# Undivided softmax weights, and the inverse sums spread over rows by TensorE

## The chip, the cores and the metric

One core of one Trainium2 chip runs the whole program. The metric is the device time of one execution in microseconds; the kernel before takes 2547.81 us (median of 3 runs, 2543.52 to 2549.69). Its profiled execution took 2541.02 us.

## What is computed

The program has two parts. The first is a mixer block (long convolution, Fourier mixing, a gated recurrent memory, and a mixture of 16 experts), which the change does not touch. The second is a stack of four transformer layers on 256 tokens of width 1024, each with attention, a residual and layer norm, and a gated feed-forward net. Attention has 16 heads of 64 dimensions and comes in three kinds: layers 0 and 3 use a sliding window with few key and value heads and a learned sink per head (kind 0); layer 1 uses three groups with different dilations, merged by their softmax denominators (kind 1); layer 2 uses causal blocks (kind 2). Where the change acts, all of them compute this:

```python
m = s.max(-1)
p = jnp.exp(s - m[..., None])
l = p.sum(-1)                      # kind 0 adds exp(sink - m)
o = jnp.einsum('bnhgqk,bnkhd->bnqhgd', p, vb) / l[...]
return o.reshape(B, S, nq) @ w_o
```

Everything is held to fp32 accuracy: a large product is done as three products of high and low parts (high times high, high times low, low times high).

## The kernel before

The five engines' programs are written out by hand; each engine works through its own list in order, and semaphores tie the lists together. Weights stream through SyncE's queue into a ring of 12 units (chunks of four units, 2 MB each). ScalarE casts each unit to its high part (split_to, L988) and VectorE makes the low part (L1361), up to eight units ahead of TensorE.

**Attention** goes by quads of four heads, four quads to a layer, q from q0 to q0 + 3. For a quad TensorE projects values, keys and queries (project_values, project), ScalarE takes the result out of PSUM (take) and VectorE rotates keys and queries (rotate). TensorE multiplies queries and keys (score), VectorE scales and masks the scores and finds the maxima (mask), and ScalarE makes exponents with their row sums (exponents, semaphore exped, once for each pair of heads). VectorE inverts the sums (shares, L1821, semaphore recip), and GpSimd multiplies each row of exponents by its inverse sum (weigh, L333, semaphore weighed).

**weighted_values** on TensorE turns the weights (turn_weights: transposes into the two PSUM banks pm[0] and pm[1], L846 to L848), ScalarE copies them out (weights_out, L1263), and gather multiplies them with the values. The gather's result is feature-major, 64 rows per head, 256 token columns for each of two pairs, in one of two PSUM banks pg that the projections use in turn too. When the quad is done (o_done), ScalarE casts the high part (oth, L1265) and VectorE subtracts it for the low part (low_output, otl, L1828). The output projection wo_part multiplies both with its weights.

**What sets the order around the change.** In layers 0 and 3 TensorE scores quads 0 to 2 between projections, does weighted_values of quad 0, the score of quad 3, weighted_values of quad 1, eight instructions for the bias (four products with ones), half of the output projection, weighted_values of quad 2, a part of the projection, weighted_values of quad 3, and the rest. ScalarE's list in these layers has weights_out of quad 0, exponents of quad 2, weights_out of quad 1, exponents of quad 3, and so on. VectorE's list has low_output of quad 0 ahead of the mask of quad 3. In layer 1 the weighted values of quads 0 to 2 stand between projections of later quads; in layer 2 those of quads 0 and 1 do, and quad 2's comes ahead of quad 3's score. In all layers the last quad's weighted values stand inside the output projection. A bank of pg is taken again only when a semaphore says that its last user's readers are through; for a quad's output this is otl_out.

Of the kernel before, what the change touches and what calls it, by code (L numbers as in the profile page):

```python
# [18 lines left out]
F32 = mybir.dt.float32  # L19
# [6 lines left out]
P = 128  # L26
# [80 lines left out]
def build_program(nc, a, out):  # L107
# [7 lines left out]
    with ExitStack() as ctx:  # L115
# [3 lines left out]
        def pb(name, shape):  # L119
            return ctx.enter_context(nc.psum_tensor(name, shape, F32))  # L120

        def alias(name, shape, base, offset, dt=F32R):

            return nc.alloc_sbuf_tensor_at(name, shape, dt, offset=base + 4 * offset)
# [44 lines left out]

        pg = [pb(f"pg{i}", [P, 512]) for i in range(2)]  # L170
        pd = pb("pd", [P, 4, 512])
        pm = [pb(f"pm{i}", [P, 512]) for i in range(2)]


        g_sig = ar[:, 0:6144].rearrange("p (m t) -> p m t", t=T)
# [54 lines left out]
        hid = alias("hid", [P, 2, 2, 2, T], rs_at, 0)  # L230
        otl = alias("otl", [P, KT, T], rs_at, 0)
        oth = alias("oth", [P, KT, T], ar_at, 14360)

        def scores(q, t):

# [13 lines left out]
        def pg_of(part, q, g):  # L249
            return pg[BANK[part, q, g] % 2]  # L250
# [20 lines left out]
        def S(name):  # L271
            if name not in sems:
                sems[name] = ctx.enter_context(nc.semaphore(name))
            return sems[name]
# [47 lines left out]

        @block.gpsimd
        def _(gp):
            def weigh(q):

                b = q % 3
                for p in range(2):
                    gp.wait_ge(S("recip"), 2 * q + p + 1)
                    for t in range(TT):  # L330
                        n = GROUPS[KINDS[q // 4]] * P * (t + 1)
                        w = scores(q, t)[:, 2 * p:2 * p + 2, 0:n]
                        last = gp.tensor_tensor(w, w, smx[:, b, 2, t, 2 * p:2 * p + 2].unsqueeze(2).to_broadcast([P, 2, n]),  # L333
                                                ALU.mult)
                    last.then_inc(S("weighed"), 1)

            def attention(layer):

                kind, q0 = KINDS[layer], 4 * layer
                for i in range(3):  # L340
                    weigh(q0 + i)
                if kind == 0:
                    gp.wait_ge(S("bo_used"), layer // 3 + 1)
                    gp.dma_start(gb[:, 0, :], row_of(f"ln_g{2 * layer}")).then_inc(S("gains_landed"), 16)
                weigh(q0 + 3)

            gp.memset(ones[:, :], 1.0)
            gp.memset(mean_w[:, :], 1.0 / D)
            gp.memset(zp[:, :, :, :], 0.0)
            gp.memset(spare, 1.0)  # L350
            gp.memset(cs, 0.0)
            gp.memset(vx[:, :, :, P:P + 1], 1.0).then_inc(S("constants"), 1)
            for i, name in enumerate(("mod2_b", "mod5_b")):
                gp.dma_start(gb[:, i, :], row_of(name)).then_inc(S("gains_landed"), 16)
            gp.dma_start(cxf, a["cx_tables"]).then_inc(S("cx_tables"), 16)
            gp.wait_ge(S("nrm_var"), 1)
            gp.memset(rs[:, 0:3684], 0.0).then_inc(S("pads_zero"), 1)
            gp.wait_ge(S("smat_used"), 32)
            gp.dma_start(w3, a["hy_w3"]).then_inc(S("w3_landed"), 16)
            gp.wait_ge(S("fn_out"), BT)  # L360
            gp.dma_start(cxf, a["dft_tables"][:, 0:2048]).then_inc(S("dft_landed"), 16)
            gp.dma_start(rs[:, 3584:4096], a["dft_tables"][:, 2048:2560]).then_inc(S("dft_landed"), 16)
            for o in range(2):
                if o:
                    gp.wait_ge(S("hy_energy"), o)
                for s in range(2):
                    gp.dma_start(hdec[:, s, :], a["hy_decay"][o * 1024:(o + 1) * 1024].partition_broadcast(P)
                                 ).then_inc(S("decay_landed"), 16)
            gp.wait_ge(S("hy_back"), 2)
            gp.dma_start(cxf[:, 0:1920], a["masks"]).then_inc(S("masks_landed"), 16)  # L370
            gp.wait_ge(S("hy_z"), 2)
            gp.dma_start(x, a["x"].rearrange("(t p) d -> p t d", p=P)).then_inc(S("x_landed"), 16)
            gp.wait_ge(S("masks_landed"), 16)
            gp.wait_ge(S("x_landed"), 16)
            gp.wait_ge(S("res_out"), 4)
            gp.dma_start(gb[:, 0, :], row_of("norm_f_w")).then_inc(S("gains_landed"), 16)
            for n in range(3, 3 + 2 * LAYERS):
                layer = (n - 3) // 2
                gp.wait_ge(S("x_normed"), 4 * (n - 1))
                if n % 2 and KINDS[layer] == 0:  # L380
                    gp.dma_start(gb[:, 0, :], row_of(f"a_bo{layer // 3}")).then_inc(S("bo_landed"), 16)
                    gp.dma_start(gb[:, 1, :], row_of(f"ln_b{n - 3}")).then_inc(S("gains_landed"), 16)
                else:
                    for i, name in enumerate(("ln_g", "ln_b")):
                        gp.dma_start(gb[:, i, :], row_of(f"{name}{n - 3}")).then_inc(S("gains_landed"), 16)
                if n % 2:
                    attention(layer)
            gp.wait_ge(S("gains_landed"), GAINS[2 + 2 * LAYERS])
# [3 lines left out]
        def _(pe):  # L392
# [439 lines left out]
            def weighted_values(q):  # L832

                kind = KINDS[q // 4]
                G = GROUPS[kind]

                def turn_weights(j):
                    p, g = j // G, j % G
                    step = 2 * PROJ[q] + j
                    if g == 0:  # L840
                        pe.wait_ge(S("weighed"), 2 * q + p + 1)
                    for i in range(2):
                        h = 2 * p + i
                        if step:
                            pe.wait_ge(S("pt_out"), 2 * step - 1 + i)
                        nc.tensor.transpose(pm[i][:, 0:P], scores(q, 0)[:, h, g * P:(g + 1) * P], ident)  # L846
                        nc.tensor.transpose(pm[i][:, P:2 * P], scores(q, 1)[:, h, g * T:g * T + P], ident)
                        nc.tensor.transpose(pm[i][:, 2 * P:3 * P], scores(q, 1)[:, h, g * T + P:(g + 1) * T], ident  # L848
                                            ).then_inc(S("pt_done"), 1)

                def gather(j):
                    p, g = j // G, j % G
                    step = 2 * PROJ[q] + j
                    pe.wait_ge(S("pt_out"), 2 * step + 2)
                    v = values_of(q, g)
                    for s in range(TT):
                        for i in range(2):
                            h = 2 * p + i
                            last = mm(dst[64 * i:64 * i + 64, p * T + s * P:(p + 1) * T], v[:, s, h * HD:(h + 1) * HD],
                                      pt[:, 2 * (step % 2) + i, s * T:T + s * P], g == 0 and s == 0,  # L860
                                      g == G - 1 and s == 1)
                    return last

                turn_weights(0)
                dst = bank("o", q, 0, "otl_out", q + 1)
                for j in range(2 * G):
                    if j + 1 < 2 * G:
                        turn_weights(j + 1)
                    last = gather(j)
                last.then_inc(S("o_done"), 1)  # L870

            for layer, kind in enumerate(KINDS):
                q0 = 4 * layer
# [85 lines left out]
        def _(act):  # L959
# [296 lines left out]
            def weights_out(q):  # L1256

                G = GROUPS[KINDS[q // 4]]
                for j in range(2 * G):
                    step = 2 * PROJ[q] + j  # L1260
                    for i in range(2):
                        act.wait_ge(S("pt_done"), 2 * step + i + 1)
                        nc.scalar.copy(pt[:, 2 * (step % 2) + i, :], pm[i][:, 0:3 * P]).then_inc(S("pt_out"), 1)  # L1263
                act.wait_ge(S("o_done"), q + 1)
                nc.scalar.copy(oth[:, 2 * (q % 4):2 * (q % 4) + 2, :],  # L1265
                               pg_of("o", q, 0)[:, :].rearrange("p (k t) -> p k t", t=T)).then_inc(S("oth_out"), 1)

            for layer, kind in enumerate(KINDS):
                q0 = 4 * layer
# [59 lines left out]
        def _(dve):  # L1329
# [493 lines left out]

            def low_output(q):

                k = 2 * (q % 4)
                dve.wait_ge(S("oth_out"), q + 1)
                V.tensor_tensor(otl[:, k:k + 2, :], pg_of("o", q, 0)[:, :].rearrange("p (k t) -> p k t", t=T),  # L1828
                                oth[:, k:k + 2, :].bitcast(F32), ALU.subtract).then_inc(S("otl_out"), 1)

            dve.wait_ge(S("masks_landed"), 16)
            for layer, kind in enumerate(KINDS):
# [307 lines left out]
```

## Time and profile before

| | |
|---|---|
| median of 3 runs | 2547.81 us |
| profiled execution | 2541.02 us, span 2539.2 us |
| TensorE matmuls busy | 2215.8 us, 87% of the span |
| VectorE, ScalarE busy | 1255.4 us, 898.1 us |
| GpSimd busy | 102.2 us |
| mean granted TensorE clock | 0.923 |

The profile comes from one execution. Busy time is the time in which an engine's own instructions run; the chain is followed back from the last instruction, at each step to what released it. The four attention stages begin at about 1042, 1358, 1884 and 2223 us, and a feed-forward stage follows each.

### The profile page before, as it was taken

The numbers are of one execution on the slowest core, as the hardware profiler recorded it, in microseconds if no ns is written. First come the engines' busy times: TensorE is split into PE (matmuls) and PEld (weight loads), VectorE is DVE, ScalarE is ACT, GpSimd is POOL, SyncE is SP. The second block draws the span as 40 slices with busy tenths as digits, with TensorE's granted clock in tenths as the row PEclk, the third lists the DMA queues.
The fourth block names the chain that finished last, engine by engine and source line by source line (L and its number), as shares of the span: only waits on it lengthen the run. The fifth ranks groups of instructions, "written<-read, shape, count | busy, mean of one in ns | idle before, by whom it ended". The sixth has DMA issues, their size and how long they took to land.

```text
span 2539.2 us, 27840 instructions
## 1 busy us (share of the span) xinstructions
PE 2215.8 (87%) x11534; PEld 1772.8 (70%) x11534; DVE 1255.4 (49%) x1892; ACT 898.1 (35%) x1448; POOL 102.2 (4%) x106
## 2 busy tenths in 40 slices
PE   2779996566879999879998999889999899987998
PEld 0327885534748888757888988768788688776876
DVE  1025702323354454755546777654567644575445
ACT  1010113321033343444433544444436434363432
POOL 0000000000000000020000011300001000010000
PEclk9688997577989999989999999999999899999999
DMA  6702341010334545424454433235543344433452
GB/s 259 316 1 97 135 166 67 9 54 0 109 122 148 192 173 192 150 82 175 169 195 150 167 133 133 100 130 185 181 167 137 145 166 169 163 117 125 166 198 84
DMA packets 30968, 357.22 MB, mean 141 GB/s; under 512 B 3544, under 2 KB 6137, under 8 KB 10170
## 3 DMA queue, kind: packets, MB, share of 16 engines
q1 hardware_dynamic: 23184, 334.51, 35.8%
q0 software_dynamic: 4464, 18.02, 2.1%
q10 hardware_dynamic: 3194, 2.91, 0.3%
q8 instruction: 92, 1.51, 0.2%
q14 instruction: 34, 0.28, 0.0%
HBM read 354.38 MB, written 1.05 MB: 140 GB/s over the span
## 4 chain that ended last, share of the span: by engine, by line
PE 74%; DVE 12%; DMA 6%; ACT 4%; issue 2%; ACTq 1%; POOL 0%; DVEq 0%
PE pg L396 48%; PE pd L396 21%; DMA ring<-in_wstream 6%; PE pm L396 3%; DVE low L1361 2%; ACTq L977 1%; PE pm L704 1%; ACT high L988 1%; DVE small L1586 1%; DVE ar L1795 1%; DVE rs L1622 1%; DVE rs L1621 1%; DVE rs L1582 1%; ACT ar L1252 1%; PE pm L846 0%
## 5 line engine op out<-in xcount | busy, mean ns | idle before, releaser
L1361 DVE TENSOR_TENSOR low<-ring,high 128x1024 fp32r<-128x1024 f32 x512 | 614.8, 1238 | 520.0 <-ACT high L988 519.8
L396 PE MATMUL pg<-high,xs 128*128 128x512 f32 (+1 forms) x2496 | 756.6, 380 | 48.8 <-DVE ar L1724 19.5
L988 ACT CAST high<-ring 128x1024 fp32r<-128x1024 f32 x512 | 515.9, 1049 | 643.6 <-DMA ring<-in_wstream 602.6
L396 PEld LDWEIGHTS pg<-high,xs 128*128 128x128 f32 x2496 | 466.5, 195 | 142.1 <-DVE ar L1724 21.4
L396 PE MATMUL pg<-low,xs 128*128 128x512 f32 (+1 forms) x1248 | 470.9, 377 | 0.0
L396 PE MATMUL pd<-high,hid 128*128 128x512 f32 x960 | 313.5, 397 | 8.0 <-DVE hid L1713 8.0
L396 PEld LDWEIGHTS pg<-low,xs 128*128 128x128 f32 x1248 | 243.4, 195 | 41.8
L396 PE MATMUL pg<-xs,high 128*128 128x256 f32 x1344 | 242.0, 283 | 0.0
L396 PEld LDWEIGHTS pd<-high,hid 128*128 128x128 f32 x960 | 181.1, 189 | 54.1 <-DVE hid L1713 11.0
L396 PEld LDWEIGHTS pg<-xs,high 128*128 128x128 f32 x1344 | 206.1, 188 | 5.0 <-issue 5.0
L396 PE MATMUL pg<-rh,ring 128*128 128x256 f32 (+1 forms) x832 | 196.2, 399 | 0.0
L396 PE MATMUL pd<-low,hid 128*128 128x512 f32 x480 | 190.1, 396 | 0.0
L396 PE MATMUL pg<-xs,low 128*128 128x256 f32 x672 | 189.1, 281 | 0.0
L396 PEld LDWEIGHTS pg<-rh,ring 128*128 128x128 f32 x832 | 159.7, 192 | 36.1 <-issue 15.6
L396 PEld LDWEIGHTS pg<-xs,low 128*128 128x128 f32 x672 | 126.5, 188 | 0.0
L396 PEld LDWEIGHTS pd<-low,hid 128*128 128x128 f32 x480 | 90.7, 189 | 21.4
L333 POOL TENSOR_TENSOR ar<-ar,small 128x256 f32<-128x256 f32 (+1 forms) x64 | 81.0, 1294 | 438.3 <-DVE small L1821 438.1
L1252 ACT ACTIVATE ar<-ar,small 128x257 f32<-128x257 f32 (+5 forms) x128 | 67.0, 525 | 38.0 <-DVE small L1815 26.6
L396 PE MATMUL pg<-ar 128*64 128x256 f32 (+2 forms) x388 | 45.9, 371 | 37.7 <-DMA ar<-in_positions 31.6
L1441 DVE SCALAR_TENSOR_TENSOR ar<-rs,vecs,ar 128x256 f32<-128x256 f32 x160 | 70.5, 482 | 2.8
L1775 DVE TENSOR_TENSOR ar<-ar,ropes 128x512 f32<-128x512 f32 x42 | 39.2, 933 | 65.5 <-ACT ar L1231 41.1
L396 PE MATMUL pd<-ar 32*128 32x256 f32 (+2 forms) x800 | 55.9, 376 | 15.2 <-DVE ar L1795 14.4
(305 smaller groups left out, 2070.9 us busy)
## 6 DMA issues: line engine op xcount, KB each, us to landing
ring<-in_wstream SPq DMA_DIRECT2D x159, 2048.0 KB, 7.7
gb<-in_long_rows POOLq DMA_DIRECT2D x21, 512.0 KB, 4.8
rh<-in_hy_decay POOLq DMA_DIRECT2D x4, 512.0 KB, 5.5
rh<-in_xt ACTq DMA_DIRECT2D x1, 1024.0 KB
rh<-in_ctx ACTq DMA_DIRECT2D x1, 1024.0 KB
cx<-in_cx_tables POOLq DMA_DIRECT2D x1, 1024.0 KB, 22.0
cx<-in_dft_tables POOLq DMA_DIRECT2D x1, 1024.0 KB, 5.1
rs<-in_x POOLq DMA_DIRECT2D x1, 1024.0 KB, 5.1
```

Of the source, the lines that this page charges most:

```text
L333: last = gp.tensor_tensor(w, w, smx[:, b, 2, t, 2 * p:2 * p + 2].unsqueeze(2).to_broadcast([P, 2, n]), ALU.mult)
L396: ins = nc.tensor.matmul(dst, lhs, rhs, start=start, stop=stop, skip_group_check=skip)
L704: last = nc.tensor.transpose(pm[u % 2][:, i * T + t * P:i * T + (t + 1) * P], hidden[:, t, i * P:(i + 1) * P], ident)
L977: act.dma_start(dst, src).then_inc(S("loaded"), 16)
L988: nc.scalar.copy(high[:, (s - split0) % NHIGH, :], ring[:, s % NRAW, :]).then_inc(S("high_done"), 1)
L1252: last = nc.scalar.activation(s, s, ACT.Exp, bias=smx[:, b, 0, t, h:h + 1], accum_out=smx[:, b, 1, t, h:h + 1])
L1361: V.tensor_tensor(low[:, s % NRAW, :], ring[:, s % NRAW, :], high[:, (s - split0) % NHIGH, :].bitcast(F32), ALU.subtract).then_inc(S("low_ ...
L1441: last = V.scalar_tensor_tensor(d, src, w[i], d, ALU.mult, ALU.add)
L1582: ins = V.scalar_tensor_tensor(half, half, ALPHA, src, ALU.mult, ALU.add)
L1586: V.bn_stats(n_stats[:, t, h, :], half).then_inc(S("vector_step"), 1)
L1621: then(V.scalar_tensor_tensor(half, half, n_mean[:, t, 0:1], gb[:, 0, cols], ALU.subtract, ALU.mult))
L1775: V.tensor_tensor(rt[:, 0, :, :], raw[:, e % 2, :, :], cos.unsqueeze(1).to_broadcast([P, 2, T]), ALU.mult)
```

## The change

GpSimd's weighing is taken out: TensorE turns the exponents undivided, and waits for exped instead of weighed. After a quad's gather TensorE does eight products: each has the inverse sums of one head and one half of the tokens, repeated over 64 columns, as weights, and the identity as the moving operand. So pm[p] holds for each pair of heads an array of 64 equal rows per head, with the inverse sum of each token in its column. ScalarE copies that to SBUF (spread), VectorE multiplies the gather's result by it (scaled), and the high and low parts are then made from scaled, out of SBUF. spread lies in the memory of oth and scaled in that of otl. The bank of pg is free from o_scaled on, and the next quad's first transposes wait for share_out.

```diff
-        pm = [pb(f"pm{i}", [P, 512]) for i in range(2)]
+        pm_pair = pb("pm", [P, 2, 512])
+        pm = [pm_pair[:, i, :] for i in range(2)]
...
+        scaled = alias("scaled", [P, KT, T], rs_at, 0, F32)
+        spread = alias("spread", [P, KT, T], ar_at, 14360, F32)
...
-            def weigh(q):
...
-                for i in range(3):
-                    weigh(q0 + i)
...
-                weigh(q0 + 3)
...
                     if g == 0:
-                        pe.wait_ge(S("weighed"), 2 * q + p + 1)
+                        pe.wait_ge(S("exped"), 2 * q + p + 1)
+                    if j == 0 and q:
+                        pe.wait_ge(S("share_out"), q)
...
-                dst = bank("o", q, 0, "otl_out", q + 1)
+                dst = bank("o", q, 0, "o_scaled", q + 1)
...
                 last.then_inc(S("o_done"), 1)
+                pe.wait_ge(S("recip"), 2 * q + 2)
+                for p in range(2):
+                    for t in range(TT):
+                        for i in range(2):
+                            h = 2 * p + i
+                            last = mm(pm[p][64 * i:64 * i + 64, t * P:(t + 1) * P],
+                                      smx[:, q % 3, 2, t, h:h + 1].to_broadcast([P, HD]), ident, True, True)
+                last.then_inc(S("share_done"), 1)
...
-                act.wait_ge(S("o_done"), q + 1)
-                nc.scalar.copy(oth[:, 2 * (q % 4):2 * (q % 4) + 2, :],
-                               pg_of("o", q, 0)[:, :].rearrange("p (k t) -> p k t", t=T)).then_inc(S("oth_out"), 1)
+                ks = slice(2 * (q % 4), 2 * (q % 4) + 2)
+                act.wait_ge(S("share_done"), q + 1)
+                nc.scalar.copy(spread[:, ks, :], pm_pair[:, :, 0:T]).then_inc(S("share_out"), 1)
+                act.wait_ge(S("o_scaled"), q + 1)
+                nc.scalar.copy(oth[:, ks, :], scaled[:, ks, :]).then_inc(S("oth_out"), 1)
...
-                k = 2 * (q % 4)
+                ks = slice(2 * (q % 4), 2 * (q % 4) + 2)
+                dve.wait_ge(S("o_done"), q + 1)
+                dve.wait_ge(S("share_out"), q + 1)
+                V.tensor_tensor(scaled[:, ks, :], pg_of("o", q, 0)[:, :].rearrange("p (k t) -> p k t", t=T),
+                                spread[:, ks, :], ALU.mult).then_inc(S("o_scaled"), 1)
                 dve.wait_ge(S("oth_out"), q + 1)
-                V.tensor_tensor(otl[:, k:k + 2, :], pg_of("o", q, 0)[:, :].rearrange("p (k t) -> p k t", t=T),
-                                oth[:, k:k + 2, :].bitcast(F32), ALU.subtract).then_inc(S("otl_out"), 1)
+                V.tensor_tensor(otl[:, ks, :], scaled[:, ks, :], oth[:, ks, :].bitcast(F32), ALU.subtract).then_inc(S("otl_out"), 1)
```

## Rows read from the trace of the kernel before

**Rows 1.** The page: chain by engine, and GpSimd's weighing (busy, mean ns).

```profile
PE 74%; DVE 12%; DMA 6%; ACT 4%; issue 2%; ACTq 1%; POOL 0%; DVEq 0%
...
L333 POOL TENSOR_TENSOR ar<-ar,small 128x256 f32<-128x256 f32 (+1 forms) x64 | 81.0, 1294 | 438.3 <-DVE small L1821 438.1
```

**Rows 2.** Busy time by stretch: layer 0's attention, its feed-forward, layer 1's attention.

```profile
1042.00:1130.00 88.00, 75.18 (x574) 62.46 (x574) 49.23 (x75) 46.17 (x114) 13.27 (x18) 0.90 0.31 114
1150.00:1355.00 205.00, 194.98 (x855) 157.13 (x854) 105.72 (x129) 82.56 (x108) 1.12 (x2) 0.98 0.46 169
1358.00:1660.00 302.00, 283.21 (x2492) 261.57 (x2493) 209.00 (x249) 147.05 (x234) 40.48 (x16) 0.97 0.38 137
```

**Rows 3.** View of line 333: who waited for it (us, times).

```profile
  PE pm L846: 2.5, 2
```

**Rows 4.** Chain of waits, layer 3, last quad (start, length, what).

```profile
2281.45 0.11 PE pm L848
...
2309.16 1.52 PE pg L396 x16
...
2310.70 0.59 ACT oth L1265
...
2311.31 0.70 DVE otl L1828
...
2312.06 3.06 PE pd L396 x12
```

**Rows 5.** Timeline of TensorE, layer 3: first gather, bias products, first projection product.

```profile
2272.92 2.83 PE L396 MATMUL pg<-ar 128*64 128x256 f32 x16
...
2282.98 3.69 PE L396 MATMUL pd<-gb,ones 1*128 1x512 f32 x8
2286.61 0.50 PE L396 MATMUL pd<-high,oth 128*128 128x512 f32 x1
```

**Rows 6.** Timeline of ScalarE, layer 3: high part, first exponent; a weight cast.

```profile
2275.80 0.58 ACT L1265 CAST oth<-pg 128x512 fp32r<-128x512 f32 x1 [2.29 <-PE pg L396]
2276.28 0.41 ACT L1252 ACTIVATE ar<-ar,small 128x129 f32<-128x129 f32 x1
...
2334.93 1.04 ACT L988 CAST high<-ring 128x1024 fp32r<-128x1024 f32 x1
```

**Rows 7.** Timeline of VectorE, layer 3: low part of the first quad.

```profile
2277.24 0.68 DVE L1828 TENSOR_TENSOR otl<-pg,oth 128x512 fp32r<-128x512 f32 x1
```

**Rows 8.** Layer 2, third quad: two pieces of the chain, then ScalarE's timeline.

```profile
1965.41 3.81 POOL ar L333 x4
...
1974.83 1.83 DVE ar L1795 x2
...
1968.33 0.86 ACT L1263 COPY ar<-pm 128x384 f32<-128x384 f32 x2
```

**Rows 9.** Chain of waits: projections behind a gather, layers 1 and 2.

```profile
1547.47 7.38 PE pg L396 x64
...
1952.85 7.39 PE pg L396 x64
```

**Rows 10.** Timeline of VectorE: multiplies beside the weighing (first, last) and without it.

```profile
1451.86 2.78 DVE L1775 TENSOR_TENSOR ar<-ar,ropes 128x512 f32<-128x512 f32 x1 [2.02 <-ACT ar L1231]
...
1468.65 0.68 DVE L1775 TENSOR_TENSOR ar<-ar,ropes 128x512 f32<-128x512 f32 x1
...
1945.59 1.26 DVE L1777 TENSOR_TENSOR ar<-ar,ropes 128x256 f32<-128x256 f32 x1
```

**Rows 11.** TensorE's gaps in layer 1, and stretches behind (granted clock: last figure but two).

```profile
1470.21 0.30 PE L846 MATMUL pm<-consts,ar 128*128 128x128 f32 x1 [3.83 <-ACT ar L1263]
...
1472.00:1476.00 4.00, 4.00 (x26) 2.75 (x24) 1.01 (x1) 1.40 (x4) 0.00 (x0) 0.66 0.00 0
...
1602.91 0.30 PE L846 MATMUL pm<-consts,ar 128*128 128x128 f32 x1 [2.38 <-ACT ar L1263]
...
1604.00:1608.00 4.00, 4.00 (x39) 2.79 (x36) 3.53 (x5) 2.05 (x5) 0.00 (x0) 1.00 0.64 270
```

More of the change, by code:

```diff
@@ L324, in _ @@
         def _(gp):
-            def weigh(q):
[L327 to L335, printed above, removed]
             def attention(layer):
-                kind, q0 = KINDS[layer], 4 * layer
-                for i in range(3):
-                    weigh(q0 + i)
-                if kind == 0:
+                if KINDS[layer] == 0:
                     gp.wait_ge(S("bo_used"), layer // 3 + 1)
                     gp.dma_start(gb[:, 0, :], row_of(f"ln_g{2 * layer}")).then_inc(S("gains_landed"), 16)
-                weigh(q0 + 3)
             gp.memset(ones[:, :], 1.0)
```

## The prediction

> **What bounds the kernel now.** I read the page first, then the stretches by stage, then who waits for the lines that the change removes, then the chain of waits through each attention stage. The page gives a span of 2539.2 us, with TensorE on 74% of the chain that ended last and GpSimd on none of it, although GpSimd's weighing multiplies (L333) are busy for 81.0 us [rows 1]. By stage, TensorE is busy for 195.0 of 205 us in a feed-forward stretch and for 283.2 of 302 us in layer 1's attention, but for only 75.2 of 88 us in layer 0's [rows 2]: what attention loses is not made up in a later stage that has idle time to give, because the feed-forward stretches are TensorE's own time. The waits show that TensorE waited for the weighing for 2.5 us, in two places [rows 3]. So the part that the change removes is almost all hidden: GpSimd multiplies one quad's weights while TensorE still projects or scores another.
>
> What is not hidden is the end of an attention stage. There TensorE has nothing else to do: the last gather (1.52 us) is followed by ScalarE's copy of the high part (0.59), VectorE's low part (0.70) and then the output projection, in that order, with TensorE idle for 1.4 us [rows 4]. The program has six such places: the last quad of each of the four layers, and the third quad of layers 0 and 3, whose gather is also followed at once by the projection that needs it (the chain shows the same four steps at each).
>
> **The change, part by part.** (a) 64 GpSimd multiplies go, 81.0 us busy. On the path that is worth what TensorE waited, at most 2.5 us [rows 1, 3]. In layer 2 the chain does pass through them (3.81 us, ending at 1969.2), but ScalarE starts its copy of the first turned weights only at 1968.33, being held by weight casts ahead of it [rows 8]; without GpSimd the second pair's transposes could start at 1968.33 + 0.39 + 0.14 = 1968.9 instead of 1969.3. I take 0.4 us of gain there, zero elsewhere.
>
> (b) Eight fp32 products per quad are added. The trace shows fp32 products as two instructions each (the gather's 8 products stand as 16), so 16 instructions of 128 columns by 64 weights. The nearest row is the gather: 16 instructions of 192 columns on average in 1.52 us at the full clock, so 1.52 x 128/192 = 1.0 us; at the low clock 2.83 us, so 1.9 us. From above, a 128x128 transpose with its own weight load steps by 0.11 us, so 16 x 0.11 = 1.8 us [rows 4, 5]. I take 1.1 us at full clock (the gather has the same 64-wide weights), bounds 1.0 and 1.8. They cannot be hidden: they stand in TensorE's own queue ahead of the next work.
>
> (c) The way from gather to projection gets longer. Before: oth, otl (1.3 us). After: products, ScalarE's copy of the spread factors out of PSUM, VectorE's multiply, oth, otl. The copy has the size of the oth copy, 0.58 us; the multiply that of otl, 0.70 [rows 4, 6]. The new oth reads SBUF instead of PSUM: between 0.58 and the 1.04 us of a 128x1024 cast [rows 6], I take the lower end plus 0.05, as it has half of the latter's columns. The handoffs themselves cost 0.02 to 0.04 each, as now. So 1.1 + 0.58 + 0.70 + 0.05 + 0.07 = 2.5 us per exposed place; bounds 2.3 (1.0 + 0.58 + 0.70) and 3.7 (1.8 + 0.58 + 0.70 + 0.5 + 0.1). Six places: 15.0 us.
>
> (d) In layers 0 and 3 the same wait also stands in ScalarE's queue ahead of exponents. Now oth of the first quad starts at 2275.80 and the third quad's exponents follow at 2276.28 [rows 6]; the next gather waits for that queue, since the second quad's turned weights are copied only after those eight exponents. After: the clock is low here (the gather ahead takes 2.83 us), so the products take 1.9 us, then copy 0.58, multiply 0.70 (VectorE is free: it would have started its low part at 2277.24 [rows 7]), oth 0.6 in place of 0.48: the exponents start 3.3 us later, and so do the second quad's gather and the bias products behind it (now at 2282.98 [rows 5]). Ahead of those stand the second quad's own products, 1.1 us: 4.4 us later. The projection now starts at 2286.61, right after the bias products, with the second quad's low part already there; afterwards both are about level (the low part comes 1.1 + 0.58 + 0.70 + 0.63 + 0.70 = 3.7 us after the gather, the bias products end 1.1 + 3.6 = 4.7 us after it), so the bias products still cover that second chain. 4.4 us in each of two layers: 8.8 us; bounds 2.4 (full clock throughout, part of the ScalarE wait filled) and 7 (the clock stays low in the longer gap).
>
> (e) In layers 1 and 2 the other five quads are followed by projections or scores without a pause (64 projection matmuls, 7.38 us, right behind the gather) [rows 9]. There the longer hand-over on ScalarE and VectorE is covered by 6 us or more of projection, and only the products remain: 5 x 1.1 = 5.5 us, bounds 5 and 9. If that cover were gone, each would cost 2.5.
>
> (f) Layer 2's third quad is between: score products follow, but VectorE's mask of the last quad, which the output projection waits for, stands behind the low part in VectorE's queue (it starts at 1974.83 [rows 8]). It moves by the 2.5 us of (c) less the 0.4 of (a), 2.1 us. This is one of the five quads of (e), where 1.1 us of it is counted, so 1.0 us more; bounds 0 and 2.
>
> New waits: VectorE now stands in low_output for o_done and the copy, with masks and reciprocals queued behind; in layers 0 and 3 the last quad's mask moves by some 2.5 us, but the exponents that need it stand behind the second quad's hand-over on ScalarE, which moves by more, so (d) covers it. TensorE's wait for share_out at a quad's first transposes comes after score or projection work and costs nothing. The wait for the reciprocals is met: they come right after the exponents.
>
> Sum: 15.0 + 8.8 + 5.5 + 1.0 = 30.3 us. The profiled execution took 2541.0 us, 6.8 under the median of the runs shown (2547.8); 2541.0 + 30.3 = 2571.3, and against that median 2578.1 us. I predict the latter, 1.2% slower.
>
> **The rivals.** First, VectorE's relief. Beside GpSimd's multiplies VectorE's own two-input work is stretched: the same 128x512 multiply takes 2.78 us during weighing and 0.68 without [rows 10]. With three such stretches of some 2 us in a quad, three quads of layer 1 lose 18 us; in layer 2, where a half-size multiply takes 1.26 us [rows 10], I estimate 1.7 us in each of three quads: 23 us in all. The Trainium skill, SBUF — State Buffer, section "SBUF: two separate sides", says that a VectorE operation with two SBUF inputs and a GpSimd operation that reads SBUF take turns at one shared pair of ports, and that the loser stands still for a whole instruction; the trace agrees, with 2.78 us against 0.68. If VectorE set the pace of layers 1 and 2, the change would end at 30.3 - 23 = +7 us, 2555 us, which is no change that can be told. It decides only where TensorE waits for VectorE's low halves or ropes; against it, at layer 1's first weights TensorE waits 3.83 us for ScalarE's copy, not for VectorE [rows 11], and the projections there run without a gap. With (b) to (f) at their lower bounds (+24) as well it would be +1 us.
>
> Second, TensorE's clock. After a gap of 3.83 us ahead of the second transposes the granted clock of the next stretch was 0.66; after one of 2.38 us it stayed 1.00 [rows 11]. Idle time at the six places grows from 1.4 to 2.7 us, between the two. Should the clock drop to its lower level (1.2 of 2.4 GHz) at each, and some 3 us of work behind each run at half speed, that is 6 x 3 = 18 us more: +48 us, 2596 us. The Trainium skill, TensorE: Matmul & The Clock Gate, Part 1, likewise has the half rate as the resting state, which activity lifts; the trace agrees, with 0.66 against 1.00.
>
> Third, part of it is absorbed: the delays of (d) to (f) fall into times in which TensorE waits for something else anyway, and only the six places remain: +15 us, 2563 us. For it speaks that TensorE is idle for 13 of the 88 us of layer 0's stretch [rows 2]; against it, that these waits follow from its own earlier work, through ScalarE's queue, and so move with it.
>
> That the removed multiplies were on the path after all, by many times 2.5 us, I take as part of the first.
>
> **How the numbers follow.** 0.3%, 8 us, is about what a measurement of this kernel can tell from no change. Forecast 0.60, clock 0.17, absorbed 0.13, VectorE's relief 0.10, of which 0.04 below -8 us (VectorE's masks and reductions quicker too) and 0.06 within 8. The first three are all slower: 0.90. The range of 2562 to 2600 holds the forecast with its bounds (2.3 to 3.7 us at six places, 2.4 to 7 twice, 5 to 9, 0 to 2: +24 to +47), the absorbed case and most of the clock case.
>
> **What would show it.** In the profile after: no GpSimd multiplies; 16 more instructions behind each gather, 1.0 to 1.2 us at full clock; at the six places a chain gather, products, ScalarE copy, VectorE multiply, oth, otl, projection with about 2.7 us of TensorE idle where there were 1.4; third-quad exponents of layers 0 and 3 some 3.3 us later after the first gather; stage lengths up by 9 us (layers 0 and 3) and about 6 (layers 1 and 2), feed-forward stretches unchanged. I am wrong if attention in layers 1 and 2 gets shorter (VectorE paced it), or if the feed-forward stretches give the time back.

## The result: slower by 1.4%

The changed kernel took 2583.28 us (median of 4 runs, 2581.1 to 2589.77) and the kernel before 2548.75 us (4 runs): a ratio of 1.0137, 95% interval 1.0105 to 1.0169, or +34.5 us. Run once more beside other kernels it stood at 1.0140 [1.0113, 1.0167]. The forecast was 2578 us, with a range of 2562 to 2600 and a chance of 0.90 for slower: direction, size and the main terms came out; the time was 5 us short, and the sum of the added terms (30.3 us) 4 us. Two executions far outside all others, 2944 us of the kernel before and 8931 us of it with another order (below), are left out of the ratios.

The profiled execution took 2583.75 us, with a span of 2581.9 (2539.2 before). First the page of the changed kernel: its chain by engine, which answers to [rows 1], then the busy time of the engines and the group of the new multiply.

```profile
PE 75%; DVE 11%; DMA 6%; ACT 5%; issue 2%; ACTq 1%; POOL 0%; DVEq 0%
...
PE 2243.3 (87%) x11790; PEld 1795.8 (70%) x11790; DVE 1240.5 (48%) x1908; ACT 907.9 (35%) x1464; POOL 20.8 (1%) x42
...
L1828 DVE TENSOR_TENSOR scaled<-pg,spread 128x512 f32<-128x512 f32 x16 | 11.0, 689 | 117.8 <-ACT spread L1263 117.8
```

GpSimd's 81 us of weighing are gone and the chain's shares have hardly moved. That is the pattern of work that was not on the path. The new multiply is small as well (11.0 us for 16), but it waited 117.8 us for the copy ahead of it: it is a link in a chain.

Where the time went is read from the stages. From one stage's load of the gains to the next, in us, in the profiled execution of each kernel (att. 0 is the attention stage of layer 0, FF 0 its feed-forward stage; layer 3's feed-forward runs to the end):

| | att. 0 | FF 0 | att. 1 | FF 1 | att. 2 | FF 2 | att. 3 | FF 3 |
|---|---|---|---|---|---|---|---|---|
| before | 109.3 | 206.7 | 320.5 | 205.0 | 132.1 | 207.0 | 109.5 | 208.1 |
| changed | 121.3 | 206.4 | 329.5 | 206.8 | 137.6 | 206.7 | 125.2 | 207.6 |
| changed, again | 124.5 | 206.9 | 325.2 | 207.4 | 137.9 | 206.8 | 120.1 | 207.8 |

The four attention stages take 671.4 us before and 713.5 and 707.6 after. The feed-forward stages take 826.9, 827.5 and 828.9: nothing is given back there. The busy times of stretches of the changed kernel, against [rows 2] (layer 0's attention, its feed-forward, layer 1's attention; columns as there):

```profile
1042.00:1142.00 100.00, 81.31 (x638) 67.93 (x638) 52.54 (x79) 49.03 (x119) 0.53 (x1) 0.90 0.28 101
1162.00:1367.00 205.00, 194.91 (x856) 157.50 (x855) 106.07 (x130) 82.47 (x108) 1.05 (x2) 0.98 0.47 170
1370.00:1680.00 310.00, 288.95 (x2552) 266.15 (x2553) 191.10 (x252) 148.86 (x237) 0.00 (x0) 0.96 0.36 133
```

The feed-forward row is the old one almost to the figure. In layer 1 VectorE's busy time fell from 209.0 us in 302 to 191.1 in 310, and the multiply by the rope tables that stood beside the weighing, 2.78 us in [rows 10], now takes what it takes alone:

```profile
1463.22 0.69 DVE L1774 TENSOR_TENSOR ar<-ar,ropes 128x512 f32<-128x512 f32 x1 [1.34 <-ACT ar L1228]
```

So VectorE did get its 18 us back, as the first rival worked them out. The stage is longer all the same.

The chain of waits through the last quad of layer 3, against [rows 4] (start, length, what):

```profile
2348.83 1.49 PE pg L383 x16
2350.32 0.90 PE pm L383 x16
...
2351.24 0.59 ACT spread L1263
...
2351.93 0.70 DVE scaled L1828
...
2352.65 0.63 ACT oth L1265
...
2353.30 0.70 DVE otl L1831
...
2354.05 4.37 PE pd L383 x12
```

From the gather's start to the projection's it is 5.22 us where it was 2.90: +2.32. The 12 projection instructions behind it took 4.37 us where they took 3.06. TensorE's timeline shows why (last quad but one; the bracket is the idle time ahead):

```profile
2342.38 0.51 PE L383 MATMUL pd<-high,oth 128*128 128x512 f32 x1 [2.85 <-DVE otl L1831]
2342.72 0.39 PE L383 MATMUL pd<-low,oth 128*128 128x512 f32 x1
...
2343.51 0.63 PE L383 MATMUL pd<-low,oth 128*128 128x512 f32 x1
```

The first products run at the full clock (0.39), and after a microsecond of work the same instruction takes 0.63: the clock has fallen to its lower level inside the piece (granted clock of its 4.6 us: 0.63), behind an idle 2.85 us. By stretch (granted clock: last figure but two), first the kernel before in layer 3 (first to second gather; on to the end of the projection's first half; the two hand-overs):

```profile
2272.92:2281.56 8.64, 6.55 (x63) 4.72 (x64) 8.57 (x16) 5.72 (x21) 3.17 (x4) 0.77 0.00 0
2281.56:2299.54 17.98, 17.98 (x74) 12.66 (x75) 1.29 (x6) 4.67 (x19) 6.93 (x9) 0.91 0.34 119
2299.54:2315.12 15.58, 12.10 (x82) 9.03 (x80) 6.10 (x6) 9.89 (x16) 0.00 (x0) 1.00 0.08 34
```

and the same three stretches of the changed kernel:

```profile
2302.25:2313.79 11.54, 7.76 (x79) 5.92 (x80) 9.52 (x19) 6.41 (x22) 0.00 (x0) 0.80 0.01 3
2313.79:2335.32 21.53, 21.53 (x90) 14.75 (x91) 1.74 (x4) 5.20 (x19) 0.53 (x1) 0.79 0.29 100
2335.32:2358.40 23.08, 16.70 (x114) 12.93 (x112) 7.49 (x8) 11.13 (x18) 0.00 (x0) 0.85 0.05 21
```

The hand-over stretch went from 1.00 to 0.85, the projection's first half from 0.91 to 0.79.

### The profile page after: what moved, and what is told of

It is laid out like the page before. It is cut to its first block, busy times and chain, and to the rows that moved or that the text cites. A ratio compares the mean times of both kernels' runs of the same rounds, so it can differ in the third digit from the quotient of the medians.

```text
span 2581.9 us, 28334 instructions
## 1 busy us (share of the span) xinstructions
PE 2243.3 (87%) x11790; PEld 1795.8 (70%) x11790; DVE 1240.5 (48%) x1908; ACT 907.9 (35%) x1464; POOL 20.8 (1%) x42
## 3 DMA queue, kind: packets, MB, share of 16 engines
HBM read 354.38 MB, written 1.05 MB: 138 GB/s over the span
## 4 chain that ended last, share of the span: by engine, by line
PE 75%; DVE 11%; DMA 6%; ACT 5%; issue 2%; ACTq 1%; POOL 0%; DVEq 0%
PE pg L383 48%; PE pd L383 21%; DMA ring<-in_wstream 6%; PE pm L383 4%; DVE low L1360 2%; ACTq L974 1%; ACT high L985 1%; PE pm L691 1%; DVE ar L1794 1%; DVE small L1585 1%; DVE rs L1621 1%; DVE rs L1620 1%; ACT ar L1249 1%; PE pm L835 1%; DVE rs L1581 1%
## 5 line engine op out<-in xcount | busy, mean ns | idle before, releaser
L1360 DVE TENSOR_TENSOR low<-ring,high 128x1024 fp32r<-128x1024 f32 x512 | 605.4, 1220 | 536.3 <-ACT high L985 536.0
L383 PE MATMUL pd<-high,oth 128*128 128x512 f32 x128 | 56.5, 441 | 22.2 <-DVE otl L1831 17.1
L1828 DVE TENSOR_TENSOR scaled<-pg,spread 128x512 f32<-128x512 f32 x16 | 11.0, 689 | 117.8 <-ACT spread L1263 117.8
```

The source lines that it names most:

```text
L383: ins = nc.tensor.matmul(dst, lhs, rhs, start=start, stop=stop, skip_group_check=skip)
L1360: V.tensor_tensor(low[:, s % NRAW, :], ring[:, s % NRAW, :], high[:, (s - split0) % NHIGH, :].bitcast(F32), ALU.subtract).then_inc(S("low_ ...
```

## The experiments

Theory A is the forecast: the hidden weighing is worth nothing, the longer hand-over costs most, the products the rest. B is VectorE's relief, C that the products themselves carry the loss. Each verdict is the ratio to the kernel before on the same chip, and a difference in us is the ratio less one, times the median of the kernel before. The edits are shown in short: lines are drawn together, and "..." marks what is left out.

**No division at all.** The weighing and what waits for it go; nothing takes its place.

```
-  for p in range(2): ... gp.tensor_tensor(w, w, smx[...]..., ALU.mult)
-  pe.wait_ge(S("weighed"), 2 * q + p + 1)
+  pe.wait_ge(S("exped"), 2 * q + p + 1)
```

> Leaves the division out altogether: GpSimd's weighing is gone as in the change, and nothing stands in its place (no products, no spread copy, no multiply; high and low parts straight from the gather as before). Theory A, the hand-over: the weighing was hidden, so 0 to 3 us under the kernel before (2546 to 2549). Theory B, VectorE's relief and the weighing were worth a lot and the new chain costs all the more: 15 to 23 us under the kernel before.

Measured 2546.98 us, ratio 1.0000 [0.9982, 1.0017]. Layer 1's attention, over the same stretch as the third of [rows 2]:

```profile
1358.00:1660.00 302.00, 282.15 (x2490) 260.57 (x2491) 189.75 (x250) 146.95 (x235) 1.05 (x2) 0.98 0.38 137
```

VectorE is busy 19.3 us less in this stretch (209.00 to 189.75), TensorE 1.1 us less, and the time is what it was. B falls: VectorE's slowed instructions were slack. Everything the change could gain is worth less than this run can tell, 4.6 us at most by its interval.

**The products alone.** The kernel before, with the products added behind each gather and their result unread.

```
+  for p in range(2): for t in range(TT): for i in range(2):
+      mm(pm[p][...], smx[:, q % 3, 2, t, h:h + 1].to_broadcast([P, HD]), ident, True, True)
```

> The kernel before, with the eight products added behind each gather and nobody reading them. Theory A: they show only where TensorE has other work queued behind them: 0.87 us in five quads of layers 1 and 2 and 0.9 in the second quad of layers 0 and 3, some 6 us over the kernel before; at the six places they run beside the high and low parts. Theory C, TensorE's added work is the cost: 14 us or more (16 x 0.9).

Measured 2553.46 us, 1.0020 [1.0005, 1.0036]: +5.1 us. At the six hand-overs they fill time in which TensorE would be idle; its idle time there (1.4 us in the kernel before) is

```profile
1133.02 0.50 PE L396 MATMUL pd<-high,oth 128*128 128x512 f32 x1 [0.54 <-DVE otl L1835]
```

C falls: the products by themselves are a small part of the 34.5 us.

**The chain without the products.** The changed kernel; ScalarE's copy reads what lies in the bank and waits for the gather.

```
-  last = mm(pm[p][...], smx[...].to_broadcast([P, HD]), ident, True, True)
-  act.wait_ge(S("share_done"), q + 1)
+  act.wait_ge(S("o_done"), q + 1)
```

> The changed kernel without the eight products: ScalarE copies what the transposes left in PSUM, so the factors are wrong and the chain copy, multiply, high, low stands as it is. Theory A: 16 x 0.9 us and 1.2 us at the low clock go, 15 us under the changed kernel, some 19 us over the kernel before. Theory C: all but 5 us of the loss goes. If the clock's falls hang on the length of the gaps, 5 us more go than in theory A.

Measured 2573.66 us, 1.0105 [1.0078, 1.0132]: +26.7 us, three quarters of the loss, and 8 more than A said. Part of the excess is seen in the trace: without the products TensorE is idle as long as in the changed kernel, and behind that idle time the projection's 12 instructions took 4.30 to 4.63 us at four of the six places (timeline, then chain, of layer 3).

```profile
2328.60 0.50 PE L383 MATMUL pd<-high,oth 128*128 128x512 f32 x1 [2.86 <-DVE otl L1823]
```

```profile
2328.60 4.30 PE pd L383 x12
...
2339.40 4.63 PE pd L383 x12
```

**Products ahead of the gather.** In layers 0 and 3 and the last quads, products and copy come before the gather, into a free bank, so that they lie in its shadow.

```
+  early = kind == 0 or q % 4 == 3
+  if early: spread_out(other_of(q))          # ahead of the gather
+  nc.scalar.copy(spread[:, ks, :], other_of(q) if early else pm_pair[:, :, 0:T])
```

> The changed kernel with the products and the spread copy moved ahead of the gather in all quads of layers 0 and 3 and in the last quad of layers 1 and 2: they are made into the other PSUM bank of the projections while TensorE waits for the copies of the turned weights. Theory A: the hand-over after the gather keeps only VectorE's multiply (0.75 us more than before the change), 1.3 us less at six places, and in layers 0 and 3 about 4 us less each ahead of the exponents: 16 us under the changed kernel, 18 over the kernel before. Theory C: no change against the changed kernel, since the same products run.

Measured 2575.73 us, 1.0104 [1.0085, 1.0122], against 1.0137 for the change: some 8 us less where 16 were expected, and the two intervals overlap. The hand-over shrank as expected, from the gather's 1.52 us straight to VectorE, but not what surrounds it. The chain through layer 0 (middle, then first hand-over):

```profile
1096.16 1.22 DVE small L1827
1097.38 0.61 DVE scaled L1841
...
1105.90 20.50 PE pd L386 x56
...
1128.89 1.52 PE pg L386 x16
...
1130.43 0.70 DVE scaled L1841
```

In the middle, VectorE's multiply now stands behind the maxima in its own queue (it starts as they end), so the exponents do not come earlier; and the projection's first half took 20.50 us at a granted clock of 0.72, where it took 16.49 in the kernel before and 18.05 in the changed one.

**ScalarE's order.** The high part of quad 0's output goes behind the third quad's exponents, to take step (d)'s wait out of ScalarE's queue.

```
-  act.wait_ge(S("o_scaled"), q + 1)
-  nc.scalar.copy(oth[:, ks, :], scaled[:, ks, :])
+  if high: high_output(q)                    # quad 0: called after the exponents
```

> The changed kernel with another order in layers 0 and 3: ScalarE makes the first quad's high part behind the third quad's exponents instead of ahead of them, and VectorE the low part behind the fourth quad's mask. Theory A, step (d): the exponents no longer wait for products, copy and multiply; they start up to 3 us earlier, 2 to 3 us less in each of the two layers, 5 us under the changed kernel. If step (d) is only a stall in the shadow of another: no change.

Measured 2580.07 us, 1.0138 [1.0114, 1.0163]: no different from the change, a miss of 5 us. The chain of layer 3:

```profile
2301.00 2.76 PE pg L383 x16
2303.76 1.73 PE pm L383 x16
...
2305.51 0.59 ACT spread L1268
2306.10 3.52 ACT ar L1249 x16
...
2311.49 1.49 PE pg L383 x16
```

The exponents follow the copy at once, but that copy still stands in ScalarE's queue and still waits for the products: from first to second gather it is 10.49 us, 1.05 less than the change's 11.54 and 1.9 more than before. The order was a part of the wait, the products ahead of the copy the rest, and the 1.05 us in two layers is less than the run can tell.

**TensorE kept busy.** Transposes whose result nobody reads fill TensorE's idle time: 12 in each of the six hand-overs, and in the middle of layers 0 and 3 14 in each of the first two quads and 24 ahead of the third quad's score (first in the changed kernel, then, in the middle alone, in the kernel before).

```
+  for _ in range(14 if kind == 0 and q % 4 < 2 else 0): nc.tensor.transpose(dst[:, 0:P], ident, ident)
+  if q % 4 == 3 or kind == 0 and q % 4 == 2:
+      pe.wait_ge(S("share_out"), q + 1)
+      for _ in range(12): nc.tensor.transpose(pm[0][:, 0:P], ident, ident)
...
+  for _ in range(24): nc.tensor.transpose(pm[0][:, 0:P], ident, ident)     # ahead of score(q0 + 2, 0)
```

> The changed kernel with transposes of the identity, read by nobody, in TensorE's gaps: in layers 0 and 3 24 ahead of the third quad's score and 14 between the two halves of the turned weights in the first two quads (into the bank that the gather then opens), and 12 behind the spread copy at the six places. Theory A with the clock: the excess over the forecast's 30 us is TensorE at its lower clock behind gaps; the second gather and the first half of the projection in layers 0 and 3 go back to full clock (5 us each) and the falls at layer 3's hand-overs go (3 us): 10 to 13 us under the changed kernel. Theory A without the clock: no change, or 1 to 2 us more where a filler is in the way.

> The kernel before with the same fillers, but none at the six places, whose gaps are short there. If the clock hangs on these gaps: the gather at 2272.92 (2.83 us) and the first third of the projection run at full clock, 3 to 4 us less in each of layers 0 and 3, 7 us under the kernel before. If not: no change.

Measured 2578.38 us, 1.0131 [1.0107, 1.0155], and 2548.17 us, 1.0009 [0.9990, 1.0029]: neither gained what was expected. The fillers raised the clock, though not everywhere: the first gather still took 2.83 us, and layer 0's second one 2.73. Layer 3 of the changed kernel with them (from 36.8 us into the stage to the second gather; then the two hand-overs):

```profile
2278.80:2306.60 27.80, 19.77 (x206) 17.03 (x206) 21.43 (x38) 17.25 (x53) 0.00 (x0) 0.94 0.07 27
...
2327.02:2347.30 20.28, 16.96 (x139) 13.40 (x137) 7.54 (x9) 11.14 (x18) 0.00 (x0) 1.00 0.06 25
```

The same middle stretch without fillers:

```profile
2286.00:2313.79 27.79, 16.34 (x145) 12.88 (x145) 21.51 (x38) 16.34 (x49) 0.00 (x0) 0.73 0.06 27
```

The clock is 0.94 instead of 0.73 and the stretch as long as it was (27.80, 27.79). With the fillers the chain there runs through VectorE's masks and maxima and ScalarE's exponents up to the last transposes ahead of the gather, so a faster TensorE only waits (chain of the same run):

```profile
2298.65 1.46 DVE small L1822 x2
...
2301.72 3.53 ACT ar L1257 x16
```

In the hand-overs the clock did count: 1.00 instead of 0.85, and all six projections behind them at full speed. What that saves, some 4 us by the estimate below, is less than the run's interval (6 us either way) can tell. The projection's first half in the middle was no better (18.11 and 18.05 us): it has no idle time to fill.

**All three, and then the high part first.** Early products, ScalarE's order and the fillers of the middle together ("all three"); then the same with fillers between gather and projection and with the projection behind a hand-over taking all products of the high part (they need only oth) before those of the low part. This last edit was also made by itself in both kernels, beside the changed kernel once more.

```
+  for l, rs in ((0, (0, 1)), (1, (0,))):     # all of oth, then otl
+      pe.wait_ge(S(("oth_out", "otl_out")[l]), q + 1)
+      for n in ns: ... last = mm(pd[:, n % 2, :], (oth, otl)[l][:, k, 0:P], w[r][:, o:o + 512], ...)
```

> Early products, the other order and the fillers of layers 0 and 3 (none at the six places) together. Theory A with the clock: 1.3 us less at six places, 5 us by the order, 10 us by the clock: 20 us under the changed kernel, 14 over the kernel before, which is the products of five quads and the multiply of 0.75 us at six places, and some 4 us more. Theory A without the clock: 10 us under the changed kernel.

> Early products, ScalarE's and VectorE's other order and the fillers as in the run before that had all of them, and with it the high parts first and ten filler transposes behind the gather at the six places. 4 us by the order and 3 us by the clock under that run: 14 us over the kernel before. Under 5 would mean that the change can be had for nothing; a time under the kernel before is not expected.

> The kernel before, with the projection's pieces behind the six hand-overs in another order: TensorE starts with the eight products that use the high part of the output and waits for the low part only ahead of the other four. The way from gather to projection loses VectorE's 0.70 us at six places: 4 us under the kernel before, 2542. If the hand-over is not on the path: no change.

> The same order in the changed kernel. The hand-over is 0.70 us shorter at six places, 4 us, and TensorE's gap goes from 2.8 to 2.1 us, so that fewer of the pieces behind it should run at the low clock (now 2 of 6 in its profile, 1.5 us each): 4 to 7 us under the changed kernel, 28 to 31 over the kernel before. If gaps don't matter to the clock: 4.

> The changed kernel once more, for a narrower interval and a second profile of the same program: 1.0137 of the kernel before as measured, +35 us. If the clock falls at the hand-overs come with the program, the same two pieces in layer 3 run at the low clock (4.61 and 4.37 us); if they are a matter of chance, others do, or none.

| kernel | us | ratio to before | attention stages, us |
|---|---|---|---|
| all three | 2569.07 | 1.0083 [1.0061, 1.0105] | 692.6 |
| all, high part first | 2558.71 | 1.0047 [1.0032, 1.0062] | 687.1 |
| before, high part first | 2545.75 | 0.9984 [0.9967, 1.0000] | 672.1 |
| changed, high part first | 2580.98 | 1.0128 [1.0102, 1.0155] | 707.6 |
| changed, again | 2581.78 | 1.0140 [1.0113, 1.0167] | 707.6 |

All three together stand 21 us over the kernel before where 14 were expected; with fillers behind the gather and the high part first it is 12, for 14 expected. The changed kernel run again took the time that was expected. The high part first alone cannot be told from it (1.0128 against 1.0140), where 4 to 7 us were expected. Of the 35.6 us lost, 23.6 come back by arranging the new chain well: products ahead of the gather, another order on ScalarE, fillers behind the gather, and a projection that starts without waiting for the low part. What each brings in this combination was not separated. TensorE's timeline of the kernel with all of them, at layer 0's first hand-over:

```profile
1121.04 1.56 PE L386 MATMUL pg<-ar 128*64 128x256 f32 x16
1122.54 1.31 PE L882 MATMUL pm<-consts 128*128 128x128 f32 x10
1124.05 0.50 PE L386 MATMUL pd<-high,oth 128*128 128x512 f32 x1 [0.20 <-ACT oth L1282]
```

TensorE is idle for 0.20 us instead of 2.85, and of the 3.01 us from the gather's start to the projection 2.85 are the gather itself (1.52), VectorE's multiply (0.70) and oth (0.63). The remaining +12 us are real, with an interval of 0.3 to 0.6%. In the kernel before, the high part first takes otl out of the hand-over (chain at layer 0):

```profile
1128.21 1.52 PE pg L396 x16
...
1130.39 3.05 PE pd L396 x12
```

That is 2.18 us from gather to projection where [rows 4] have 2.90. At the two third quads the whole 0.72 us is gained. At the four last quads the chain no longer ends with the projection: it runs through ScalarE's cast of the next weights (1.06 us) and VectorE's low parts of them (2.36 us, ahead of the residual in its queue), and in layer 0 some 0.6 us are left. By the ratio the gain is 4.1 us, but the medians lie 0.7 us apart, the attention stages of the profile took 672.1 us for 671.4, and the interval ends at 1.0000: it is not shown that this version is faster. If it is, it is the fairer measure, as the kernel before can have this order too: the best changed kernel would then be 16 us behind it and not 12.

## Why the prediction was right, and where it was short

**What bounds it, and (a).** Right. The weighing was hidden, and the run without it took the same time. The 0.4 us of gain is below what can be seen.

**(b), the products.** 1.1 us at full clock was meant; they took 0.87 to 0.90. Behind a gather at the low clock 1.9 was meant, and 1.0 to 1.7 was seen, as the clock rose inside some of them. The estimate from the gather's columns (1.0) was the better end. One slip of counting: layers 1 and 2 have six quads besides their last ones, not five; that and the smaller price about cancel (6 x 0.87 = 5.2 against 5.5).

**(c), the hand-over.** 2.5 us meant, 2.31 to 2.34 measured at full clock, six times 14.0 instead of 15.0. The new oth took 0.63 us from SBUF, the 0.58 plus 0.05 that was put in. TensorE's gap, 2.7 meant, was 2.85.

**(d), layers 0 and 3.** The step was right in kind and the stage too small, 9.4 us each (with two hand-overs) against 12.1 and 15.7. The pieces, from the chains of both kernels, in us more than before:

| piece | meant | layer 0 | layer 3 |
|---|---|---|---|
| stage's start to first gather | 0 | 0.6 | 1.7 |
| first to second gather | 3.3 | 2.6 | 2.9 |
| second quad's products | 1.1 | 1.5 | 0.9 |
| second gather itself | 0 | 1.3 | 1.1 |
| bias products and first half of the projection | 0 | 1.6 | 1.6 |
| two hand-overs with their projections | 5.0 | 4.6 | 7.5 |

The wait in ScalarE's queue, which the prediction traced from the exponents, came out at 2.6 and 2.9 for 3.3. In the timeline of ScalarE it is seen as forecast (against [rows 6]): the copy, a wait for VectorE, oth, then the exponents.

```profile
2306.35 0.58 ACT L1263 COPY spread<-pm 128x512 f32<-128x512 f32 x1 [3.58 <-PE pm L383]
2307.76 0.62 ACT L1265 CAST oth<-scaled 128x512 fp32r<-128x512 f32 x1 [0.83 <-DVE scaled L1828]
2308.29 0.40 ACT L1249 ACTIVATE ar<-ar,small 128x129 f32<-128x129 f32 x1
```

The first row is not the change's doing: ahead of anything that it touches, layer 3's first 122 projection instructions took 16.85 us where they took 15.34 (15.35 in the second profile), and the granted clock of the stage's first 12.8 us was 0.87 where it was 1.00. What else was not meant is TensorE's own work taking longer, which the windows above show at a lower granted clock. The prediction priced the low clock for the products of one quad and left the second gather, the projection's first half and the pieces behind the hand-overs at the speed they had before.

**(e) and (f), layers 1 and 2.** 11.5 us meant in all, with their two hand-overs; measured 14.4 in one profile (9.0 and 5.4) and 10.4 in the other (4.7 and 5.8). The products take 5.2 of it and the hand-overs 4.6. The mask of (f) can be read in the chain of layer 2, from the end of the third quad's gather to the projection, first in the kernel before (the mask between the two lines is in [rows 8]), then in the changed one:

```profile
1973.24 1.57 PE pd L396 x32
...
1976.70 14.14 PE pd L396 x60
```

```profile
1995.28 0.90 PE pm L383 x16
...
1998.96 1.74 DVE ar L1794 x2
...
2000.74 15.69 PE pd L383 x60
```

That is 5.46 us where it was 3.46, 2.0 more for 2.1 meant, and 1.1 without the products for 1.0 meant. Not meant is that the 60 instructions behind it took 15.69 us where they took 14.14: TensorE's gap grew there from 1.94 to 3.07 us, and the granted clock of the next 6 us was 0.72 in both profiles of the changed kernel, 1.00 in the kernel before.

**The rivals.** VectorE's relief is out: it happened (19 us less busy in layer 1) and was worth nothing. The absorbed case is out too: beside the six places, the delay from first to second gather (2.6 and 2.9 us) and the wait for the mask of (f) (1.1 us) stand in the chain. The clock rival was a part of the truth. Its place was right (six hand-overs), its size too large: it meant 3 us at each, every time. Measured are 1.3 to 1.6 us, in 12 of 24 cases with the changed kernel's gap of 2.85 us (its two profiles, the run without the products and the one with ScalarE's other order); as an estimate that is 6 x 12/24 x 1.5, some 4.4 us in a run. The low clock shows at two more places. The second gather of layers 0 and 3 took 2.35 to 2.76 us in all four cases of the changed kernel and 1.49 in all ten of the five profiles with the old hand-over: 2.1 to 2.3 us in a run. And the projection behind layer 2's last mask lost 1.6 us.

The steps at full clock sum to 14.0 (hand-overs) + 5.5 (first to second gather) + 1.8 (second quads' products) + 5.2 (other products) + 1.1 (mask) = 27.6 us; the median is 34.5 to 35.6 above the kernel before. So some 7 to 8 us are left for the clock, and the three places above make 8. The forecast's 30.3 us came this near by two errors that partly cancel: its steps were some 3 us too dear, and the clock, which it left to a rival, stood at nothing. The clock's share is an estimate from traces; no run held the clock up and changed nothing else, and the one with fillers could not tell 4 us. Whether the projection's first half adds to it stays open: of its pieces three of four were long (18.1 us) in the changed kernel, and three of ten with the old hand-over.

## To carry to other kernels

Taking work off an engine that nobody waits for gains nothing, and such work must not be traded for anything on the path; look at who waits for it before counting its busy time, and do the same for an engine that it slows. Dividing after a product instead of before it saves multiplies, but moves them to the one place where the next engine has nothing else to do, and each handed-over step there costs its full length (0.59, 0.70 and 0.9 us here), six times over. When such a chain is needed, put its parts that do not depend on the product ahead of it, and let the consumer start on the half that is ready first: together with the fillers and the other order that took the loss from 36 us to 12 here, and what each of them is worth alone was at or below what a run could tell.

## What the chip showed that was not expected

At the six hand-overs the clock behind one and the same gap fell in some cases and stayed in others. The 12 projection instructions there take 3.04 to 3.06 us at the full clock and 4.3 to 4.6 when it falls. With 0.2 to 0.7 us idle (the products alone, the fillers, the high part first in the kernel before and with all edits) none of 24 was long; with 1.4 us (the kernel before, no division, the kernel before with fillers) none of 18; with 2.1 to 2.2 us (early products, all three, the changed kernel with the high part first) 3 of 18; with 2.85 us 12 of 24, and not at the same places in two runs of one and the same kernel. Layers 0 and 3 of the changed kernel run again, against 3.04, 3.05, 4.61 and 4.37 at these four places in its first profile:

```profile
1133.41 4.38 PE pd L383 x12
...
1145.09 4.57 PE pd L383 x12
...
2339.16 4.60 PE pd L383 x12
...
2350.81 3.06 PE pd L383 x12
```

The length of the gap does not decide it alone. TensorE is idle for 2.0 us ahead of the projection behind layer 1's last mask in all fourteen profiles, the kernel before included, and the granted clock of the 6 us from there on was 0.52 to 0.72 in every one; at the same place of layer 2 the low clock showed in none of five profiles with a gap of 1.9 us and in five of nine with 3.0 to 3.1 us. A gap of 2.85 us at a hand-over therefore has a price that is a mean, here 0.7 us (an estimate, 12/24 x 1.5), and an experiment that changes idle time by a microsecond can change the clock's share along with its own. The Trainium skill, TensorE: Matmul & The Clock Gate, Part 1, gives the half rate as the state that idle time brings back. The traces agree behind the hand-overs' gaps of 2.1 us and more, in 15 of 42 cases. The fillers show besides that a clock won back (0.73 to 0.94) is worth nothing where TensorE does not set the pace.
